# Numerators over three PSUM banks, scores and state updates in one, and moved pauses in the side work of a hybrid decoder

## The edit

The list of P1 has `ho` of the first half ahead of the second state update. The numerators go by pairs of heads round banks 3, 4 and 5 (`nbank`), and the waits for free banks are for each pair (`ymlp`). The scores move from bank 3 to bank 2, which the state updates use too, with waits in both directions. In the QKV list the samples' chunk has rests before four more heads' steps (`hq` 1, 2, 5, 6), and three more stand ahead of it.

```diff
--- before.py
+++ after.py
@@ -164,7 +164,7 @@
     def more(*s):
         return [s] if nxt is not None else []
     for hq in range(8):
-        if hq == 4:
+        if hq == 4 or c == 9 and hq in (1, 2, 5, 6):
             st.append(("rest",))
         st.append(("py", c, hq))
         if hq + 3 < 8:
@@ -177,7 +177,7 @@
     return st + [("yt", c, 0), ("rest",), ("yt", c, 1)]
 
 
-QKV_SIDE = [("bt", 9), ("b", 9, 0), ("b", 9, 1)]
+QKV_SIDE = [("bt", 9), ("b", 9, 0), ("rest",), ("b", 9, 1), ("rest",), ("rest",)]
 for c_ in ORDER:
     QKV_SIDE += ssd_steps(c_)
 QKV_SIDE += [("rest",)] * 4
@@ -195,8 +195,8 @@
 
     def nxt(*st):
         return [st] if c < 8 else []
-    st = [("nu", c, 0), ("cu", c, 0), ("kl", c)] + nxt("kt", c + 1) + [("cu", c, 1)] + nxt("kq", c + 1, 0) + nxt("cs", c + 1, 0)
-    st += [("ho", c, 0), ("rest",), ("nu", c, 1), ("cu", c, 2)] + nxt("kq", c + 1, 1) + [("cu", c, 3)]
+    st = [("nu", c, 0), ("cu", c, 0), ("kl", c)] + nxt("kt", c + 1) + [("ho", c, 0), ("cu", c, 1)] + nxt("kq", c + 1, 0) + nxt("cs", c + 1, 0)
+    st += [("rest",), ("nu", c, 1), ("cu", c, 2)] + nxt("kq", c + 1, 1) + [("cu", c, 3)]
     if c < 7:
         st.append(("ml", c + 2))
     st += nxt("cs", c + 1, 1) + [("ho", c, 1)]
@@ -499,6 +499,10 @@
         def ybank(use):
 
             return bank(YB[use % 3])
+
+        def nbank(c, hf, j):
+
+            return bank(2 + 2 * hf + j // 2 if c == 9 else (3, 4, 5)[(4 * c + 2 * hf + j // 2) % 3])
 
         def h64(ap):
             return ap.rearrange("p (h q) -> p h q", q=64)
@@ -1046,7 +1050,9 @@
                     if hf == 0:
                         e.wait_ge(s_q[c % 2], at["q_in", c])
                     e.wait_ge(s_dve, at["WT", c, 0] if hf else at["WT", c - 1, 1] if c else at["yml", 9, 1])
-                    kq(c, hf, 3)
+                    if c:
+                        e.wait_ge(s_dve, at["C_add", c - 1, 1 + hf])
+                    kq(c, hf, 2)
                 elif st[0] == "nu":
                     c, hf = st[1:]
                     L = LT[c]
@@ -1055,15 +1061,18 @@
                     e.wait_ge(s_dve, at["nsc", c])
                     e.wait_ge(s_v[c % 2], at["v_in", c])
                     if hf:
-                        e.wait_ge(s_dve, at["yml", c, 0])
+                        e.wait_ge(s_dve, at["rin", c, 0])
                     else:
-                        e.wait_ge(s_dve, at["yml", PREVC[c], 1])
+                        e.wait_ge(s_dve, at["rin", c - 1, 1] if c else at["yml", 9, 1])
                         e.wait_ge(s_dve, at["ksal", c])
                         for h in range(8):
                             e.matmul(bank(6)[:, 8 + h:9 + h], lhsT=ksal[par(c)][0:L, h * 128:(h + 1) * 128], rhs=onesb[0:L, :], start=True, stop=True)
                     for j in range(4):
                         h = 4 * hf + j
-                        np_ = bank(4 + j // 2)[0:L, (j % 2) * 256:(j % 2) * 256 + 256]
+                        use = 4 * c + 2 * hf + j // 2
+                        if j % 2 == 0 and use >= 3:
+                            e.wait_ge(s_dve, at["ymlp", (use - 3) // 4, (use - 3) % 4])
+                        np_ = nbank(c, hf, j)[0:L, (j % 2) * 256:(j % 2) * 256 + 256]
                         e.matmul(np_, lhsT=WT[par(c)][0:L, h * L:h * L + L], rhs=v_c[c % 2][0:L, h * 256:(h + 1) * 256], start=j % 2 == 0, stop=False)
                         e.matmul(np_, lhsT=qc[c % 2][:, h, 0:L], rhs=Csc[hf][:, j * 256:j * 256 + 256], start=False, stop=j % 2 == 1)
                         e.matmul(bank(6)[0:L, h:h + 1], lhsT=WT[par(c)][0:L, h * L:h * L + L], rhs=onesb[0:L, :], start=True, stop=False)
@@ -1072,10 +1081,12 @@
                 elif st[0] == "cu":
                     c, i = st[1:]
                     L = LT[c]
-                    if i:
+                    if i >= 2 and c < 8:
+                        e.wait_ge(s_dve, at["WT", c + 1, i - 2])
+                    elif i:
                         e.wait_ge(s_dve, at["C_add", c, i - 1])
-                    elif c:
-                        e.wait_ge(s_dve, at["C_add", c - 1, 3])
+                    else:
+                        e.wait_ge(s_dve, at["C_add", c - 1, 3] if c else at["WT", 0, 1])
                     for j in range(2):
                         h = 2 * i + j
                         m = e.matmul(bank(2)[:, j * 256:j * 256 + 256], lhsT=ksal[par(c)][0:L, h * 128:(h + 1) * 128], rhs=v_c[c % 2][0:L, h * 256:(h + 1) * 256], start=True, stop=True)
@@ -1470,7 +1481,7 @@
                 L = LT[c]
                 own()
                 for j in range(4):
-                    m = e.activation(out=jk[j][0:L, :], in_=bank(b0 + j // 2)[0:L, (j % 2) * 256:(j % 2) * 256 + 256], func=AF.Square, accum_out=ssqM[0:L, c, 4 * hf + j:4 * hf + j + 1])
+                    m = e.activation(out=jk[j][0:L, :], in_=nbank(c, hf, j)[0:L, (j % 2) * 256:(j % 2) * 256 + 256], func=AF.Square, accum_out=ssqM[0:L, c, 4 * hf + j:4 * hf + j + 1])
                 m.then_inc(s_act, act("ssqM", c, hf))
 
             def rt_heads(c, hf):
@@ -2059,8 +2070,9 @@
                         e.wait_ge(s_pe, at["yn", PREVC[c], 1])
                 for j in range(4):
                     h = 4 * hf + j
-                    stt(yml[0:L, h * 256:(h + 1) * 256], bank(b0 + j // 2)[0:L, (j % 2) * 256:(j % 2) * 256 + 256], f_[:, j:j + 1], og[c % 2][0:L, h * 256:(h + 1) * 256],
-                        ALU.mult, ALU.mult, "yml", c, hf)
+                    stt(yml[0:L, h * 256:(h + 1) * 256], nbank(c, hf, j)[0:L, (j % 2) * 256:(j % 2) * 256 + 256], f_[:, j:j + 1], og[c % 2][0:L, h * 256:(h + 1) * 256],
+                        ALU.mult, ALU.mult, "ymlp", c, 2 * hf + j // 2)
+                at["yml", c, hf] = dve.n
             for st in P1_STEPS:
                 if st[0] == "p1":
                     n, hf = st[1:]
@@ -2091,7 +2103,7 @@
                     c, hf = st[1:]
                     if hf == 0 and c >= 2:
                         e.wait_ge(s_pe, at["nu", c - 2, 1])
-                    WT_of(c, hf, 3)
+                    WT_of(c, hf, 2)
                 elif st[0] == "cs" and st[2] == 0:
                     c = st[1]
                     own()
```

## The program it belongs to

```python
def step(carry, inp):                         # mlstm_scan, one chunk, 8 heads
    Cp, npv, mp = carry
    ...
    W = jnp.exp(Dm - m_t[:, :, None]) * jnp.einsum('bthd,bshd->btsh', qc, kc)      # scores
    wi = jnp.exp(inter - m_t)
    num = jnp.einsum('btsh,bshv->bthv', W, vc) + wi[..., None] * jnp.einsum('bthd,bhdv->bthv', qc, Cp)   # numerators
    den = jnp.sum(W, axis=2) + wi * jnp.einsum('bthd,bhd->bth', qc, npv)
    h = num / jnp.maximum(jnp.abs(den), jnp.exp(-m_t))[..., None]
    ...
    C_new = dec[..., None, None] * Cp + jnp.einsum('bsh,bshd,bshv->bhdv', sc, kc, vc)                    # state update
...
h = h + jnp.concatenate([y_ssd, y_ml], axis=-1) @ w_out
```

## Baseline

| quantity | value |
|---|---|
| time, median of three runs | 2690.38 us |
| profiled execution: its own time | 2689.75 us |
| span of the profiled (slowest) core | 2688.2 us |
| spans of the eight cores | 2653.5 to 2688.2 us |
| TensorE matmul busy | 2546.3 us (95%) |
| VectorE busy | 1430.1 us (53%) |
| ScalarE busy | 1070.3 us (40%) |
| GpSimd busy | 155.2 us (6%) |
| 700 to 740 us (start of the QKV stage): TensorE busy | 30.44 of 40 us |
| 780 to 1065 us (rest of the QKV stage): TensorE busy | 265.04 of 285 us |
| 1282 to 1472 us (P1 with its chunks): TensorE busy | 170.06 of 190 us |
| the same stretch: VectorE busy, granted clock | 119.05 us, 0.95 |

### Profiler output for the unedited kernel

One profiled execution on the slowest core, in us unless ns is written; L12 is line 12 of the kernel. 1 busy time (PEld: TensorE's weight loads), 2 busy tenths in 40 slices (PEclk: granted clock), 3 DMA queues, 4 the chain that ended last, 5 costly groups with the idle time before them and its releaser, 6 DMA issues.

```text
span 2688.2 us, 45085 instructions; the slowest of 8 cores (2653.5 to 2688.2 us)
## 1 busy us (share of the span) xinstructions
PE 2546.3 (95%) x16597; PEld 1590.2 (59%) x16597; DVE 1430.1 (53%) x1947; ACT 1070.3 (40%) x2233; POOL 155.2 (6%) x299
## 2 busy tenths in 40 slices
PE   7999999999888999889998999999999999999997
PEld 6666556555555665555665556666666666666664
DVE  6783667510377766212665336777788766411114
ACT  3440446443465554345444226555433332211111
POOL 1000000000000000000000000000000000000000
PEclk9999999999999999999999999999999999999998
DMA  9753754488645354898886887777777743345445
GB/s 250 145 124 48 157 110 98 71 192 218 154 98 101 79 118 104 203 243 205 206 220 175 234 192 186 191 201 193 195 194 197 201 81 54 93 92 98 95 83 172
DMA packets 144986, 407.80 MB, mean 152 GB/s; under 512 B 35440, under 2 KB 59000, under 8 KB 136682
## 3 DMA queue, kind: packets, MB, share of 16 engines
q0 software_dynamic: 42192, 152.49, 36.2%
q1 hardware_dynamic: 91922, 233.52, 26.4%
q10 hardware_dynamic: 10656, 18.91, 2.2%
HBM read 461.80 MB, written 95.54 MB: 207 GB/s over the span
## 4 chain that ended last, share of the span: by engine, by line
PE 82%; DMA 7%; DVE 5%; ACT 2%; issue 2%; SPq 1%; DVEq 0%; ACTq 0%; POOLq 0%
PE ps L584 39%; PE ps L595 14%; PE ps L1154 12%; PE ps L1020 4%; PE ps L848 4%; DVE arena L1600 3%; DMA zsp<-arena 2%; DVE arena L1603 2%; DMA arena<-xfull 1%; DMA ogs<-arena 1%; PE ps L1170 1%; PE ps L569 1%; DMA vsp<-arena 1%; PE ps L1111 1%; PE ps L925 1%
## 5 line engine op out<-in xcount | busy, mean ns | idle before, releaser
L584 PE MATMUL ps<-arena 128*128 128x344 bf16 (+3 forms) x6816 | 1121.2, 325 | 7.4 <-DVE arena L1600 5.9
L584 PEld LDWEIGHTS ps<-arena 128*128 128x128 bf16 x6816 | 663.3, 98 | 427.7 <-issue 9.9
L595 PE MATMUL ps<-arena 128*114 128x512 bf16 (+2 forms) x2208 | 507.2, 382 | 19.3 <-ACT arena L1450 11.0
L1603 DVE SCALAR_TENSOR_TENSOR arena<-arena,pps 128x1190 f32<-128x1190 f32 (+4 forms) x293 | 416.9, 1423 | 142.5 <-ACT arena L1559 50.9
L1600 DVE TENSOR_TENSOR arena<-arena 128x128 bf16<-128x128 f32 (+20 forms) x381 | 331.3, 892 | 201.5 <-ACT arena L1404 57.4
L595 PEld LDWEIGHTS ps<-arena 128*114 128x114 bf16 (+2 forms) x2208 | 278.2, 130 | 199.9 <-issue 27.3
L1600 DVE TENSOR_TENSOR arena<-arena,ps 128x384 f32<-128x384 f32 (+7 forms) x239 | 163.4, 706 | 355.7 <-PE ps L1154 236.1
L1154 PE MATMUL ps<-arena 128*128 128x384 bf16 x1980 | 321.9, 326 | 0.0
L2228 POOL DMA_DIRECT2D arena<-wu x290 | 153.0, 528 | 2480.5 <-PE ps L584 1043.0
L1600 DVE TENSOR_TENSOR arena<-ps,arena 128x128 f32<-128x128 f32 (+7 forms) x275 | 200.6, 763 | 176.5 <-PE ps L584 84.6
L1154 PEld LDWEIGHTS ps<-arena 128*128 128x128 bf16 x1980 | 193.7, 98 | 128.0
(11 more groups left out here) (252 smaller groups left out, 2019.5 us busy)
## 6 DMA issues: line engine op xcount, KB each, us to landing
arena<-wu POOLq DMA_DIRECT2D x290, 512.0 KB, 6.6
arena<-st_ssd SPq DMA_DIRECT2D x16, 1024.0 KB, 10.8
arena<-st_C SPq DMA_DIRECT2D x16, 1024.0 KB, 10.6
arena<-st_S SPq DMA_DIRECT2D x32, 512.0 KB, 6.8
s_ssd<-arena SPq DMA_DIRECT2D x32, 512.0 KB, 5.9
arena<-st_C SPq DMA_DIRECT2D x32, 512.0 KB, 6.0
s_C<-arena SPq DMA_DIRECT2D x32, 512.0 KB, 4.9
arena<-xres SPq DMA_DIRECT2D x16, 577.0 KB, 10.2
```

The source lines that it names most:

```text
L584: m = e.matmul(bank(b0 + si)[:, 0:n], lhsT=w[:, kc * 128:kc * 128 + 128], rhs=src[:, kc, o:o + n], start=kc == 0, stop=kc == KC - 1)
L595: m = e.matmul(out[0:L, :], lhsT=src[:, kc, off:off + L], rhs=w[:, (kc % 4) * 512:(kc % 4) * 512 + 512], start=kc == 0, stop=kc == KC - 1)
L1603: return e.scalar_tensor_tensor(out=out, in0=a, scalar=s, in1=b, op0=op0, op1=op1).then_inc(s_dve, dve(*ev))
```

## Expected

TensorE, busy for nine tenths of P1, was taken to bound the kernel where the change acts. The sum was 2690 + 12 (P1) - 4 (QKV stage) = 2698 us; predicted 2697 us, range 2673 to 2712.

## Measured

Change in run time: +0.44%.

The kernel after took 2703.74 us (median of 11 runs), the kernel before 2690.38 us beside it. The ratio is 1.0044, 95% interval 1.0031 to 1.0056: slower by some 12 us. The medians are over all runs, of which a few were disturbed, and the ratio leaves those out, so small differences are read from the ratio. The profiled execution took 2697.69 us.

The account below looks back on a forecast made before the run.

Parts of the forecast that it names:

- The wait aimed at goes: In P1, the second numerators' wait for the first half's outputs, 17.1 us over nine chunks, goes almost wholly.
- The first scores wait for VectorE's backlog: In P1, the next chunk's scores wait for VectorE's queued work, 3.1 or 1.8 us in eight chunks, about 20 us.
- The second scores and the last updates follow each other through VectorE: In P1, about one half tile too little lies between them: 1.4 us in eight chunks, 11 us.
- Small waits that exist already absorb about 2 us: In P1, existing small waits take up about 2 us of the 31 us of new waits.
- P1 longer by 12 us: P1 gives 17 us and takes 31, of which about 2 are absorbed: 12 us longer.
- The pauses fill about 4 us of the samples' wait: In the QKV stage, rests put projection halves ahead of TensorE's wait of about 8 us, filling some 4 us.
- The other side, 2672 us by a shorter backlog of VectorE,: Case against: bank 2 costs only some 5 us, samples' wait gives 6, time 2672 us; faster by over 0.5%: 0.22.

## Review

### Why the prediction was right, and which term of it was not

**The main cause.** The scores of the next chunk and the state updates of this one were put into one PSUM bank, so each must wait until VectorE has read the other out. The same change moved the outputs ahead of the second update on VectorE, which made that read 2.4 us later (in the chunk looked at it starts 3.59 us after VectorE's start on the transposed keys, and 1.15 us after it in the kernel before). TensorE, the engine that sets the time of this stage, waits 32.9 us at scores and updates in the kernel after; in the kernel before it waited 3.0 us there and 17.1 us for the outputs. Five combinations, each with P1 (the stage with the mLSTM scan) as the mean of eight cores:

| P1, us | scores in a bank of their own | scores and updates share a bank | shared, and three banks for numerators |
|---|---|---|---|
| old order | 213.0 | 227.0 | 213.5 |
| outputs moved up | 195.7 | not run | 222.8 (with the pauses) |

(Both kernels of the third column hold the pauses too, which alone leave P1 at 212.5 us.) Sharing the bank costs 14.1 us by itself. The third bank for the numerators gives back 13.5 us, since it takes their wait from 13.4 to 2.3 us. The move then adds 9.3 us: the first scores' waits rise from 8.5 to 17.6 us, and only 2.3 us of the numerators' wait are left for it to win. With the scores in their own bank the move gains 17.3 us. What it does with a shared bank and only two banks for the numerators, whose wait of 13.4 us it could still win there, is not shown.

**The wait aimed at goes: right, but with less than I thought.** It was forecast that three banks and the moved outputs together remove the 17.1 us wait of the second numerators. It went. The move alone does it: with it as the only change the kernel took 2675.2 us (ratio 0.9942), the numerators waited 1.2 us, and the third bank was not needed. That P1 gained 17.3 us there, about the size of the wait, is in part luck: idle time fell by 10.0 us, as other waits grew, and busy time by 7.3 us.

**The first scores wait for VectorE's backlog: right in kind and nearly in size.** Forecast were 3.1 or 1.8 us by how the lists fall, 20 us in eight chunks. The eight waits in the kernel after were 1.49 to 3.18 us, 17.6 us in sum. The backlog added up as said: keys 1.23 us, outputs 1.66, residual add 0.55, update 0.87, 4.5 us from the start of the first to the end of the last. The forecast's subtraction did not come out of its own terms: 4.5 us less one or two half tiles of 1.3 us and 0.4 us of update is 2.8 or 1.5 us, some 17 us in eight chunks, which is nearer to what was measured.

**The second scores and the last updates follow each other through VectorE: right.** Forecast 11 us. In the kernel after the second scores' waits sum to 5.7 us and those of the updates to 6.9 us without the last chunk, 12.5 us unrounded.

**Small waits that exist already absorb about 2 us: they did not.** The new waits were 30.1 us, forecast 31. Beside them the first chunk's scores still wait 1.3 us and the last chunk's update 1.4 us, 2.8 us unrounded, and the kernel before had 3.0 us at scores and updates.

**P1 longer by 12 us: it was 9.9.** Idle time rose by 12.2 us, and TensorE's busy time fell by 2.3 us, at a granted clock in P1 of 0.966 on the mean where it was 0.944 before. The forecast held that only TensorE's waits can be won or lost here, so this give-back was not in the sum.

**The pauses fill about 4 us of the samples' wait: wrong.** This is the step that failed. In the stage with the Q, K and V projections, TensorE's wait of about 8 us hangs on ScalarE, which waits for a store of Q and K out of a staging buffer; the pauses bring TensorE's projection halves forward, whose eviction needs that very buffer. With the pauses as the only change ScalarE waited 10.9 us on the mean of the cores instead of 6.7, and TensorE's wait was 7.3 us where it was 6.4; in the kernel after it was 6.7. The stage took 549.2 us on the mean against 547.2, but launches without the pauses reach 550.0 us too, so this difference says nothing. What was put ahead of the stall met it at its own gate. Why the store ends when it does stays open.

The Trainium skill, page "Perfetto Trace Analysis", section "DMA Instruction — HWDGE (DVE, Sync)", says that the semaphore of a DMA goes up only after its writes are confirmed, which can be long when they go to HBM. This store goes to HBM, and the trace of the kernel before has a wait of 8.26 us behind it; how much of it is confirmation no run here separates.

**The other side, 2672 us by a shorter backlog of VectorE,** did not come; but 2675.2 us was reached with the moved outputs alone and the bank left as it was. On the sum, +12 and -4 gave 2698 us; P1's 9.9 us without the 4 gives 2700 us, and the ratio gives 2702 us, with an interval of 3 us either way. So the forecast of 2697 us is near because P1's mechanism was right, and also by some luck: the 4 us that did not come and the 2 us too many for P1 have opposite signs.

The waits on the shared bank are part of sharing it: by the timeline TensorE was free at 1348.66 us, and VectorE read the update until 1351.70 us. The Trainium skill, page "PSUM — Partial Sum Buffer", section "PSUM bank collisions raise a hardware error", says that hardware does not arbitrate between two engines on one bank and asks for semaphores by bank. The trace of the kernel after fits the second part, in that every start of the scores comes after the end of VectorE's reading row (1351.85 us after 1351.70 in the chunk looked at); a run without the waits was not tried, so nothing here shows what a collision does.

### What to carry to other kernels

When a bank is freed for one pair of producers by letting two other users share one, write down for each sharer what the reading engine has queued ahead of its read, in program order: that backlog, less the work the writing engine has in between, is the new wait. Try the reordering by itself before the buffers: here the order alone gave 16 us, and on top of the shared bank and the third bank the same order cost 9.3 us of its stage. Before a pause is put in, look at whether the work that moves forward needs the resource that the stall is about: here it did, and nothing was won.

### What the runs showed of the hardware

After some waits TensorE ran on at the lower of its two clocks, 1.2 GHz. In the kernel after, TensorE was idle for 3.18 us before 1351.85; the granted clock was 0.61 in the 4.4 us behind it, so for most of it at the lower level, and the sixteen projection matmuls of 384 columns there took 4.44 us together. In the kernel before, sixteen of them with no wait ahead took 2.76 us. After the idle 1.32 us before 1361.35 in the kernel after it ran at the upper level, granted clock 1.00: twenty-four took 4.08 us. The rows, first the two of the kernel after, then the one of the kernel before:

```profile
1352.08 4.44 PE L1024 MATMUL ps<-arena 128*128 128x384 bf16 x16
...
1361.56 4.08 PE L1024 MATMUL ps<-arena 128*128 128x384 bf16 x24
```

```profile
1351.13 2.76 PE L1020 MATMUL ps<-arena 128*128 128x384 bf16 x16
```

Where the lower clock follows a wait, the stretch costs twice, as idle time and then in slower matmuls. In the kernel before, the wait of 1.77 us for the outputs (TensorE starts again at 1355.67) is soon followed by 3.7 us, from 1356.3, at a granted clock of 0.54.

And more idle time did not mean a lower clock over the stage. Means of P1 over eight cores:

| kernel | idle, us | busy, us | granted clock |
|---|---|---|---|
| before | 25.0 | 187.9 | 0.944 |
| outputs moved alone | 15.0 | 180.6 | 0.974 |
| shared bank alone | 41.8 | 185.2 | 0.976 |
| three banks, shared bank, old order | 30.5 | 183.0 | 0.982 |
| after | 37.2 | 185.6 | 0.966 |

The busy time of the same matmuls moves by up to 7 us between these kernels, which I had left out of the sum. It is longest at the lowest clock, but the clock does not order the rest: at 0.974 it is 180.6 us and at 0.976 it is 185.2 us. What sets the clock and the busy time in each pattern of waits stays open.
